# Attention: the row maximum over more than 512 keys taken in two pieces

### What does this kernel compute?

```python
s_s = jnp.einsum('bqghd,bgqkd->bghqk', qblk, kg) * scale      # selected blocks
p_s = masked_softmax(s_s, smask)
o_s = jnp.einsum('bghqk,bgqkd->bqghd', p_s, vg)
s_w = jnp.einsum('bqghd,bkgd->bghqk', qblk, kwin) * scale     # window of 512
p_w = masked_softmax(s_w, wmask)
o_w = jnp.einsum('bghqk,bkgd->bqghd', p_w, vwin)

def masked_softmax(s, mask):
    s = jnp.where(mask, s, NEG_BIG)
    m = jnp.max(s, axis=-1, keepdims=True)
    e = jnp.where(mask, jnp.exp(s - m), 0.0)
    return e / jnp.maximum(jnp.sum(e, axis=-1, keepdims=True), 1e-30)
```

### What was edited?

For a head with more than 512 keys VectorE now waits until the first bank is scored, reduces its 512 columns, then waits until the whole row is scored and reduces the remaining 128 to 512 columns; both write their negated maxima side by side. After a wait for both it takes the smaller of the two with a one-column instruction, which signals ScalarE as the one reduction did. TensorE's last product into the first bank signals a new semaphore. Heads with 512 keys or fewer are as before.

```diff
+    lengths = [hi - lo for lo, hi in (key_range(branch, i) for _, branch, i in jobs) for _ in range(HPG)]
+    wide_until = list(itertools.accumulate(int(length > HALF) for length in lengths))
+    half_scored, half_maxed = sem("half_scored"), sem("half_maxed")
+    halves = chip.at("att_negmax_halves", 205.375, [P, 2, 2])
...
             lo, hi = key_range(branch, i)
+            if hi - lo <= HALF:
+                dve.wait_ge(scored, m + 1)
+                nc.vector.tensor_reduce(negmax[:, m % 8:m % 8 + 1], pair(slot(m))[:, 0:hi - lo], AX.X, ALU.max,
+                                        negate=True).then_inc(maxed, 1)
+                return
+            count = wide_until[m]
+            part = halves[:, count % 2, :]
+            dve.wait_ge(half_scored, count)
+            nc.vector.tensor_reduce(part[:, 0:1], pair(slot(m))[:, 0:HALF], AX.X, ALU.max, negate=True).then_inc(half_maxed, 1)
             dve.wait_ge(scored, m + 1)
-            nc.vector.tensor_reduce(negmax[:, m % 8:m % 8 + 1], pair(slot(m))[:, 0:hi - lo], AX.X, ALU.max,
-                                    negate=True).then_inc(maxed, 1)
+            nc.vector.tensor_reduce(part[:, 1:2], pair(slot(m))[:, HALF:hi - lo], AX.X, ALU.max, negate=True).then_inc(half_maxed, 1)
+            dve.wait_ge(half_maxed, 2 * count)
+            nc.vector.tensor_tensor(negmax[:, m % 8:m % 8 + 1], part[:, 0:1], part[:, 1:2], ALU.min).then_inc(maxed, 1)
...
                 if diagonal:
                     last = nc.tensor.matmul(out[:, end - at - P:], chip.ident_bf[:], chip.causal[:], start=False, stop=True)
+                else:
+                    last.then_inc(half_scored, 1)
             last.then_inc(scored, 1)
```

More of the change, by code:

```diff
@@ L14 @@
+import itertools
 from contextlib import ExitStack
```

### What did one profiled run look like?

The page is one execution under the profiler, slowest core; times in us unless marked ns, Lnnn a source line. Parts: engine busy times, 40 slices in busy tenths (PEclk is TensorE's granted clock), DMA queues, the critical chain, the costliest instruction groups (busy, mean ns, idle before and its releaser), DMA issues. The chain is left out here.

```text
span 3010.7 us, 36001 instructions
## 1 busy us (share of the span) xinstructions
PE 2803.0 (93%) x13398; PEld 2274.9 (76%) x13398; DVE 1521.8 (51%) x1877; ACT 1374.1 (46%) x2131; POOL 1281.7 (43%) x780
## 2 busy tenths in 40 slices
PE   7999698989889899999999799999998999998998
PEld 5898476766657688888778587788777788887887
DVE  2005688888866555554555311222566445555554
ACT  3223678787755544444343323211354444443332
POOL 1303544343434566664534222111433766663543
PEclk9999799999999999999999899999999999999999
DMA  3101100000024222222545211433643222223553
GB/s 143 42 29 42 30 8 10 8 10 8 10 79 140 84 84 84 84 84 77 199 143 186 88 55 70 155 126 112 218 161 124 77 84 84 85 84 123 174 181 123
DMA packets 122954, 279.39 MB, mean 93 GB/s; under 512 B 41954, under 2 KB 58658, under 8 KB 115746
## 3 DMA queue, kind: packets, MB, share of 16 engines
q1 hardware_dynamic: 122788, 277.18, 27.3%
HBM read 216.39 MB, written 60.75 MB: 92 GB/s over the span
## 5 line engine op out<-in xcount | busy, mean ns | idle before, releaser
L663 POOL TENSOR_TENSOR ffn_down_w_lo<-ffn_down_raw_w,ffn_down_w_hi 128x1024 fp32r<-128x1024 f32 x88 | 214.4, 2442 | 293.9 <-ACT ffn_down_w_hi L530 293.9
L1189 PE MATMUL banks<-seven,up_z_hi 128*128 128x512 f32 x1056 | 326.7, 390 | 10.4 <-ACT up_h_v L997 8.4
L702 DVE TENSOR_TENSOR ffn_down_p_lo<-ffn_down_raw_p,ffn_down_p_hi 128x512 fp32r<-128x512 f32 x88 | 209.2, 2386 | 194.3 <-ACT ffn_down_p_hi L535 194.2
L2437 DVE TENSOR_TENSOR att_pT_lo<-banks,att_pT_hi 128x512 fp32r<-128x512 f32 (+1 forms) x296 | 201.2, 688 | 77.6 <-ACT att_pT_hi L2330 52.6
L1189 PEld LDWEIGHTS banks<-seven,up_z_hi 128*128 128x128 f32 x1056 | 197.3, 188 | 55.8 <-ACT up_h_v L997 12.7
L1189 PE MATMUL banks<-seven,up_x_hi 128*128 128x512 f32 x704 | 222.9, 398 | 13.4 <-DVE seven L737 10.6
L829 PE MATMUL banks<-ffn_down_w_hi,ffn_down_p_hi 128*128 128x512 f32 x704 | 219.4, 393 | 14.3 <-DVE ffn_down_p_lo L702 10.7
L829 PE MATMUL banks<-ffn_down_w_lo,ffn_down_p_hi 128*128 128x512 f32 x704 | 218.0, 391 | 0.0
L829 PE MATMUL banks<-ffn_down_w_hi,ffn_down_p_lo 128*128 128x512 f32 x704 | 217.7, 391 | 0.0
L2330 ACT ACTIVATE att_pT_hi<-banks 128x512 fp32r<-128x512 f32 (+1 forms) x296 | 175.3, 596 | 92.6 <-PE banks L2520 90.1
L1189 PE MATMUL banks<-seven,up_y_hi 128*128 128x512 f32 x704 | 216.9, 389 | 0.6 <-DVE seven L758 0.6
(11 more groups left out here) (336 smaller groups left out, 6919.2 us busy)
## 6 DMA issues: line engine op xcount, KB each, us to landing
up_raw<-in_ffn_w_up SPq DMA_DIRECT2D x44, 1024.0 KB, 4.8
ffn_down_raw_w<-in_ffn_w_down SPq DMA_DIRECT2D x88, 512.0 KB, 3.7
gated<-up_cg SPq DMA_DIRECT2D x44, 512.0 KB, 2.6
ffn_down_raw_p<-gated SPq DMA_DIRECT2D x88, 256.0 KB, 3.8
sg_down_raw_w<-in_sg_w_out SPq DMA_DIRECT2D x32, 512.0 KB, 3.7
out_raw_w<-in_nsa_w_out SPq DMA_DIRECT2D x16, 512.0 KB, 3.6
ffn_down_x<-x_mid SPq DMA_DIRECT2D x16, 512.0 KB, 4.5
v_raw<-in_sg_w_v SPq DMA_DIRECT2D x16, 512.0 KB, 3.6
```

The source lines that it names most:

```text
L663: self.nc.gpsimd.tensor_tensor(self.w_lo[s][:], self.raw_w[j % 2][:], self.w_hi[s][:].bitcast(F32), ALU.subtract).then_inc(self.w_lo_done, 1)
L702: self.nc.vector.tensor_tensor(lo[:], self.p_raw(j), hi[:].bitcast(F32), ALU.subtract).then_inc(self.p_lo_done, 1)
L1189: last = nc.tensor.matmul(self.bank(n, bank), a[:, k, :], self.seven.factor(product, part, k), start=(first and k == 0 and x == 0), stop=( ...
L2437: nc.vector.tensor_tensor(pT_lo[n % 2][0:rows, :], banks[0:rows, 4 + n % 2, :], pT_hi[n % 3][0:rows, :].bitcast(F32), ALU.subtract).then_i ...
```

### What were the times without the change?

| | |
|---|---|
| time, median of 3 | 3013.62 us (3003.64 to 3014.18) |
| profiled execution | 3012.42 us, span 3010.7 us |
| TensorE busy (PE) | 2803.0 us, 93% |
| VectorE busy (DVE) | 1521.8 us, 51% |
| ScalarE busy (ACT) | 1374.1 us, 46% |
| GpSimd busy (POOL) | 1281.7 us, 43% |
| row maxima (line 2430) | 256 reductions, 179.2 us, first start at 322.7 us, last at 862.0 us |

### What was predicted before the run?

TensorE's stream was taken to set the pace in 263 us of long-row attention, VectorE close behind. Of 26 to 36 us added on VectorE, about 12 us would reach the end: 3026 us, between 3010 and 3044.

### Faster or slower?

The kernel needs nearly the same time, 0.17% more.

The changed kernel takes 3015.60 us (median of 20, 3011.37 to 3019.22) beside 3010.77 us for the kernel before (median of 20): ratio 1.0017, interval 1.0011 to 1.0024. It is slower by about 5 us.

A forecast was written before the change was run, and what follows sets the result against it.

The forecast's parts named there:

- The price on VectorE: Long rows' reductions: second piece and minimum add 0.2 to 0.28 us per 640-column head, 26 to 36 us over 128.
- How full the engines are: Four attention stretches of 263 us: TensorE busy 95%, VectorE 85%, rising to about 255 us, 97%, with the change.
- two engines can't both be at 95%: Long rows: TensorE and VectorE, handing work through two or three buffers, can't both be busy 95% or more.
- How much reaches the end: Long rows: less than half of the added VectorE work hidden by idle time; about 12 us reach the end.
- where I put it: Most of the 12 us was expected where rows are longest and VectorE is already the fuller engine.
- The early start: First piece of long rows: little gain; VectorE waited 6.8 us before 80 reductions, 1.9 us before 16. Faster: 2998 us, 0.12.
- The whole: Whole kernel: 3026 us, between 3010 and 3044; chance 0.46 within 0.5%, 0.42 slower by over 0.5%.

### Why was the prediction right on the direction and wrong on the size?

**The main cause.** The change makes the kernel slower because every long row gets a one-column minimum that has to wait for both pieces. With that minimum and its wait left out and both pieces kept (so that the first piece's maximum is not used), the stretches of rows over 512 keys took 321.0 us, against 320.5 us before and 329.5 us with the change: 8.5 of 8.9 us. With one piece and the minimum they took 328.7 us. The whole changed kernel is only 4.8 us slower (3015.60 beside 3010.77 us, ratio 1.0017), since the stretches of shorter rows, whose instructions did not change, were 4 us quicker in the compared traces, at a higher granted clock.

**The price on VectorE: right.** I had worked out 0.20 to 0.28 us more for a row of 640 keys. From the reduction's start to the start of the reciprocal that follows it went from 0.74 to 1.00 us. With the minimum alone it is 0.94 us, with the second piece alone 0.79 us. The minimum costs 0.20 us, which is more than its own 0.16 us, since it can't overlap the reduction that it waits for: it starts 0.03 to 0.04 us after that one's end, where an instruction without such a wait starts 0.08 us before it. The Trainium skill (VectorE: DVE Perf Modes, the section The DRAIN you can't avoid) reports of eight copies in a row that a semaphore after each costs nothing extra. That doesn't carry over to this trace, where a wait for the instruction in front costs this 0.12 us.

**How full the engines are: wrong.** The prediction put the 128 long rows into 263 us, with VectorE busy for 85% of them, added 26 to 36 us and came to 97%. But the 263 us were only a part of the stretches with long rows. They take 320.5 us, in which VectorE was busy for 270.7 us (84%) and TensorE for 302.7 us (94%); after the change VectorE is at 293.4 of 329.5 us, 89%, and not at 97%. The addition to its busy time was 22.7 us and not 26 to 36. So VectorE never came near full on the average, and the argument that two engines can't both be at 95% did not apply.

**How much reaches the end: 12 us forecast, 8.9 us measured in the long stretches, by a partly different way.** Two things reach the end. With the reduction in one piece and the minimum placed behind the signal to ScalarE, VectorE is just as busy but the signal is on time, and the loss is 4.4 us; with the minimum in front of the signal it is 8.1 us. The 3.7 us between them come with the later start of the exponential, which my sum did not have. In these lines of the view of waits (us in total, times, longest) ScalarE waits for the maxima of all rows, before:

```profile
ACT att_p_slc L2321 <- DVE att_negmax L2430: 16.3, 17, 2.0
ACT att_p_win L2321 <- DVE att_negmax L2430: 12.2, 16, 0.8
```

and for those of long rows after:

```profile
ACT att_p_slc L2327 <- DVE att_negmax L2447: 18.1, 16, 1.4
ACT att_p_win L2327 <- DVE att_negmax L2447: 16.2, 16, 1.2
```

One of the waits before, of 2.0 us, is for a short row, so the long rows' went from 26.5 to 34.3 us. With the minimum behind the signal they are 28.2 us. What the longer turn of VectorE does is seen at TensorE, summed over the four long stretches: its transposes waited 4.7 us before for the low parts that VectorE works out, 6.4 us with the minimum behind the signal and 8.1 us with the change. Its scores waited 8.7 us for exponentials before, 8.6 us with the minimum behind the signal and 10.4 us with the change. So the scores that need the banks are a part of the 3.7 us and not all of it.

Nor is the loss where I put it, in the longest rows. In the second group, from the first exponential of one query tile to that of the next, it is 17.22 - 16.97 = 0.25 us for tile 4, 0.89 us for tile 5, 0.34 us for tile 6 and 0.92 us for tile 7, and of these 0.92 us only 0.27 us lie at the rows of 1024 keys, the rest at tile 7's rows of 640. Within a tile it comes at the first head of a job and next to it; beside a first head no finishing tiles stand, with which TensorE could fill a wait. Elsewhere an extra 0.19 to 0.23 us of one head is mostly given back at the next. That few tiles stand there is read from the kernel, and no run varied it.

**The early start: right that it is small.** With both pieces held until the whole row was scored, the stretches took 331.7 us, so it saves 2.3 us. It took away nearly all of VectorE's waiting for long rows, but that was only 11.4 us (6.8, 1.2, 1.5 and 1.9 us before the reductions of 640, 768, 896 and 1024 columns), and where VectorE had been busy elsewhere the piece came no sooner. The Trainium skill (Perfetto Trace Analysis, the section Optimizing Scalar/DVE Operations) advises that breaking up instructions may let work complete sooner when VectorE isn't saturated and causes bubbles on others. By that advice the kernel could have been faster. It wasn't: even without the joining minimum the stretches took 321.0 us, 0.5 us more than before.

**The whole: wrong, since one term was missing.** I forecast about 12 us more, 3026 us, from a median before of 3013.62 us; over 20 runs that median was 3010.77 us, and the change added 4.8 us. That the parts which the change doesn't touch might move was not in the sum. They took 221.3 and 224.0 us in two traces of the kernel before, 217.4 and 217.7 us in two of the changed kernel. From the second group on, a stretch of them takes 52.7 to 55.2 us at a mean granted clock of 0.91 or more and 57.6 to 58.6 us at 0.82 to 0.85. The ratio came out at 1.0019 once more in a second comparison, so this isn't chance alone. Over whole executions the mean granted clock averaged 0.970 in 70 of the kernel before and 0.973 in 32 of the changed kernel. What that is worth can be estimated from two short stretches of the kernel before, with the same kinds of heads: one took 53.03 us at 0.97 and the other 58.57 us at 0.83, which is 5.5 us for about 0.003 in the mean of the whole. So the difference is enough for the missing 4 us. Why the clock falls less often there after the change stays open. One delay of 2.4 us in each group, as much as the change adds, left the short stretches at 225.8 us and cost the whole 12 us (ratio 1.0039), so the longer group alone does not explain it. The stretches were short (215.6 to 217.7 us) in all four traces of kernels whose every long row signals later, and the clock of these kernels averaged 0.972 to 0.974. They took 221 to 228 us in five traces of kernels whose rows signal at about the old time, with averages of 0.967 to 0.970. One more trace of that kind, with one delay of 1.2 us in each group, had 214.7 us, but it is of the fastest of 12 executions, which averaged 0.968. So the higher clock goes with the later signals; by what way is not shown.

### What carries over to other kernels?

Cutting a reduction in two is nearly free on VectorE (0.05 us here); joining the parts by a dependent instruction, however small, is not (0.20 us and a later signal), so it pays only where the engine waits for the last part of its input by more than that. Read the wait in front of the instruction first: 11.4 us before 128 reductions could not pay for 128 minima of 0.20 us. And a difference of a few us between whole runs is best read in stretches cut at the same instructions. Those of long rows repeated to 0.2 us from trace to trace of one kernel, while the short ones, whose instructions are the same in all these kernels, took 214.7 to 228.0 us with the granted clock.

### What did the hardware show that I had not expected?

- TensorE's granted clock sits at the lower of its two levels (1.2 and 2.4 GHz) for part of nearly every short stretch, in which TensorE is busy for about 80% of the time, and almost never in the long ones, where it is busy for 94%: their clock was 1.00 in all traces but for 0.98 in two stretches of the kernel with the delay of 2.4 us. Two executions of one program differ there: the second short stretch took 55.18 us at 0.91 in one trace of the kernel before, and 53.03 us at 0.97 in the other.
- Half the loss in the long stretches did not show as a faster whole: a minimum behind the signal adds 4.4 us there and had a ratio of 1.0027 at a mean clock of 0.967, the whole change adds 8.9 us and had 1.0017 at 0.973. The intervals overlap (1.0013 to 1.0042, and 1.0011 to 1.0024), so neither is shown to be the slower.
